# Scores of the new tokens on four column quarters, and cached keys loaded before cached values

**Trace summary.** How to read it: one execution, slowest core, us unless ns; L and a number is a source line. 1 busy time by engine, 2 the same in 40 slices (tenths; PEclk the granted TensorE clock), 3 DMA queues, 4 the chain that set the end, 5 groups by cost and what they waited for, 6 DMA issues and landing times.

```text
span 2058.1 us, 34033 instructions
## 1 busy us (share of the span) xinstructions
PE 1937.7 (94%) x13470; PEld 1852.9 (90%) x13470; DVE 1432.8 (70%) x1630; ACT 830.4 (40%) x1260; POOL 677.6 (33%) x428
## 2 busy tenths in 40 slices
PE   7999999999999999999999999888999998999967
PEld 5988989889889898989999999778999998999967
DVE  4178775787548783787836751869787868777876
ACT  4136412463224632355234421655545444333322
POOL 2222221222212221212223434124545445555473
PEclk9999999999999999999999999889999999999988
DMA  4231213212141111412264434224444454444224
GB/s 149 54 104 53 63 35 96 96 32 73 46 125 45 50 54 56 127 42 73 85 224 126 125 100 149 74 90 139 149 145 143 149 199 132 151 149 144 85 81 166
DMA packets 215870, 215.03 MB, mean 104 GB/s; under 512 B 18851, under 2 KB 168995, under 8 KB 215715
## 3 DMA queue, kind: packets, MB, share of 16 engines
q1 hardware_dynamic: 215714, 212.86, 31.9%
HBM read 148.81 MB, written 64.01 MB: 103 GB/s over the span
## 4 chain that ended last, share of the span: by engine, by line
PE 67%; DVE 15%; ACT 5%; issue 5%; SPq 4%; DMA 3%; POOL 1%; DVEq 0%; POOLq 0%; ACTq 0%
PE psum L596 31%; PE psum L1266 23%; PE psum L986 2%; PE psum L434 2%; DVE arena L1903 1%; DVE arena L1987 1%; SPq L641 1%; PE psum L965 1%; PE psum L976 1%; PE psum L1019 1%; PE psum L1042 1%; SPq L643 1%; PE psum L934 1%; ACT gate_logits L1371 1%; DVE arena L1971 1%
## 5 line engine op out<-in xcount | busy, mean ns | idle before, releaser
L596 PE MATMUL psum<-h_hi,w_hi 128*128 128x352 f32 x1644 | 367.1, 331 | 18.3 <-DVE h_lo L1839 9.2
L596 PE MATMUL psum<-h_hi,w_lo 128*128 128x352 f32 x1548 | 335.2, 324 | 0.0
L596 PE MATMUL psum<-h_lo,w_hi 128*128 128x352 f32 x1548 | 334.2, 324 | 0.0
L408 POOL CAST w_hi<-w_raw 128x1024 fp32r<-128x1024 f32 x60 | 70.6, 1177 | 776.0 <-PE psum L596 757.8
L596 PEld LDWEIGHTS psum<-h_hi,w_hi 128*128 128x128 f32 x1644 | 275.9, 190 | 38.1 <-issue 24.7
L596 PEld LDWEIGHTS psum<-h_hi,w_lo 128*128 128x128 f32 x1548 | 266.5, 189 | 0.0
L596 PEld LDWEIGHTS psum<-h_lo,w_hi 128*128 128x128 f32 x1548 | 263.8, 189 | 0.0
L1903 DVE SCALAR_TENSOR_TENSOR arena<-arena,conv_w_now 128x1024 f32<-128x1024 f32 x120 | 164.9, 1374 | 2.6
L410 POOL TENSOR_TENSOR w_lo<-w_raw,w_hi 128x1024 fp32r<-128x1024 f32 x60 | 162.5, 2708 | 4.8
L1428 ACT ACTIVATE arena<-psum 128x128 f32<-128x128 f32 (+7 forms) x64 | 41.5, 649 | 138.6 <-PE psum L976 138.6
L1936 DVE TENSOR_TENSOR_SCAN arena<-arena 128x128 f32<-128x128 f32 (+7 forms) x64 | 92.7, 1448 | 2.2
(11 more groups left out here) (427 smaller groups left out, 4929.9 us busy)
## 6 DMA issues: line engine op xcount, KB each, us to landing
w_raw<-in_w_in SPq DMA_DIRECT2D x60, 512.0 KB, 3.9
w_raw<-in_w_ff SPq DMA_DIRECT2D x80, 256.0 KB, 3.9
hid_d<-h_lo_plain SPq DMA_DIRECT2D x14, 1056.0 KB, 4.2
g_d<-gate_logits SPq DMA_DIRECT2D x24, 528.0 KB, 3.0
gates<-g_d SPq DMA_DIRECT2D x24, 528.0 KB, 3.6
x_again<-hid_d SPq DMA_DIRECT2D x46, 264.0 KB, 3.4
h_lo_plain<-hid_d SPq DMA_DIRECT2D x36, 264.0 KB, 3.0
h_hi_plain<-in_w_ff SPq DMA_DIRECT2D x36, 256.0 KB, 5.6
```

Source lines behind the costliest of these rows:

```text
L408: pool.tensor_copy(wh[:, s, :, :], raw[:, s, :, :]).then_inc(w_hi_set, 1)
L596: mm = pe.matmul(ps[:, b0 + g, 0:GW], w[:, k, :], x[:, k, g * GW:(g + 1) * GW], start=(k == 0 and w is w_hi and x is xh), stop=(k == kt - ...
```

**Starting point.**

| what | before |
|---|---|
| median of 3 runs | 2054.58 us (2048.99 to 2055.4) |
| span of the profiled execution | 2058.1 us |
| TensorE products busy | 1937.7 us (94%) |
| TensorE weight loads busy | 1852.9 us (90%) |
| VectorE busy | 1432.8 us (70%) |
| ScalarE busy | 830.4 us (40%) |
| GpSimd busy | 677.6 us (33%) |
| share of the chain that ended last | PE 67%, DVE 15%, ACT 5%, issue 5%, SPq 4%, DMA 3% |

**Task.**

```python
def _sb_block(q, k, v, bias, q_pos, k_pos):
    z = jnp.einsum('bhqd,bhkd->bhqk', q, k) * (SB_HEAD_DIM ** -0.5) + bias[None, :, None, None]
    mask = k_pos[None, :] < q_pos[:, None]
    log_beta = jax.nn.log_sigmoid(z)
    log_rest = jnp.where(mask, jax.nn.log_sigmoid(-z), 0.0)
    tail = lax.cumsum(log_rest, axis=3, reverse=True) - log_rest
    A = jnp.where(mask, jnp.exp(log_beta + tail), 0.0)
    return jnp.einsum('bhqk,bhkd->bhqd', A, v)
...
    k_all = jnp.concatenate([past['k'].astype(dt), kb], axis=1)
    v_all = jnp.concatenate([past['v'].astype(dt), vb], axis=1)
```

**Patch.** The eight score products no longer share 64 rows. Sequence b = 4h + j goes to row quarter j (32 rows, of which 16 are used: h picks the first or second eight), from weights of 32 columns; each quarter adds up two products in place of eight. The copy, mask, clip, cumulative sum and exponentials of the new tokens now cover 128 rows in place of 64, and so do the transposes and the copies behind them. The product with the new keys has 128 columns of weights in place of 64. The values product reads the weights at the new places. In the transfer queue the 16 key pages come first, then the weights of the fourth unit (`load(3)`), then the 16 value pages; keys and values have semaphores of their own, and the values are waited for at step 9.

```diff
@@ sync: group
                 for i in range(NSEQ * NPG):
                     b, g = divmod(i, NPG)
                     sp.dma_start(ksv[:, b, g, :], dr["kcT"][...]).then_inc(ks_in.sem, 16)
+                load = lambda jj: load_unit2(sp, PRE + jj, p, cols_of(jj, p, more))
+                load(3)
+                for i in range(NSEQ * NPG):
+                    b, g = divmod(i, NPG)
                     sp.dma_start(vsv[:, b, g, :], dr["vc"][...])
-                                 ...then_inc(ks_in.sem, 16)
+                                 ...then_inc(vs_in.sem, 16)
...
-                load(3)
                 wait_apart(sp, staged.at(p, -3))
@@ tensor: sample_scores
-                ks_in.wait(pe, p, 32 * NSEQ * NPG)
+                ks_in.wait(pe, p, 16 * NSEQ * NPG)
                 q_pad.wait(pe, p, 1)
                 z_read.wait(pe, p, 4)
                 for b in range(NSEQ):
-                    pe.matmul(ps[0:64, 4, 0:PAST], A(A_QPAD + 64 * b, 64), ksv[:, b, :],
-                              start=(b == 0), stop=(b == NSEQ - 1))
-                pe.matmul(ps[0:64, 4, PAST:SBK], A(A_QFULL, 64), kT[:, TP:T], start=True, stop=True)\
+                    h, j = divmod(b, 4)
+                    pe.matmul(ps[32 * j:32 * j + 32, 4, 0:PAST], A(A_QPAD + 32 * b, 32), ksv[:, b, :],
+                              start=(h == 0), stop=(h == 1))
+                pe.matmul(ps[:, 4, PAST:SBK], A(A_QFULL, P), kT[:, TP:T], start=True, stop=True)\
                     .then_inc(zs_ready.sem, 1)
@@ tensor: sample_turn
-                    pe.transpose(ps[:, 6, 64 * j:64 * j + 64], A(A_ZS + P * j, P, slice(0, 64)), ident[0:64, 0:64])
-                pe.transpose(ps[0:SM, 6, 128:192], A(A_ZS + PAST, SM, slice(0, 64)), ident[0:64, 0:64])\
-                    .then_inc(ts_done.sem, 1)
+                    pe.transpose(ps[:, 6, P * j:P * j + P], A(A_ZS + P * j, P), ident)
+                pe.transpose(ps[0:SM, 6, 2 * P:3 * P], A(A_ZS + PAST, SM), ident).then_inc(ts_done.sem, 1)
@@ tensor: unit_with_values
                 ats_ready.wait(pe, p, 1)
-                pe.matmul(ps[:, 6, 256:320], vtok[0:SM, 8, :], ats[0:SM, 2, :], start=True, stop=False,
-                          skip_group_check=True)
+                vs_in.wait(pe, p, 16 * NSEQ * NPG)
+                pe.matmul(ps[:, 6, 384:448], vtok[0:SM, 8, :], atn, start=True, stop=False, skip_group_check=True)
...
-                            mm = pe.matmul(ps[:, 6, 256 + 8 * b:264 + 8 * b], vsv[:, b, page, :],
-                                           ats[:, page, 8 * b:8 * b + 8], start=False,
+                            at = 32 * (b % 4) + 8 * (b // 4)
+                            mm = pe.matmul(ps[:, 6, 384 + 8 * b:392 + 8 * b], vsv[:, b, page, :],
+                                           ats[:, page, at:at + 8], start=False,
```

More of the change, by code:

```diff
@@ L84 @@
 A_Z, A_L, A_AT = (0, 1024, 2048), (3072, 4096), 5120
-A_KS, A_VS, A_QPAD, A_QFULL, A_VT, A_ZS, A_LS, A_ATS = 6144, 8192, 10240, 10816, 10880, 12032, 12320, 12608
+A_KS, A_VS, A_QPAD, A_QFULL, A_VT, A_ZS, A_LS, A_ATN = 6144, 8192, 10240, 10512, 10880, 12032, 12320, 12608
 A_OB, A_U, A_US, A_ACC = 12832, 13888, 14944, 15216
@@ L281, in build @@
         prev_in = S("conv_prev_in", 16)
-        ks_in = S("cache_in", 32 * NSEQ * NPG)
+        ks_in = S("keys_in", 16 * NSEQ * NPG)
         z_ready, z_read = S("z_ready", NSET), S("z_read", 2 * NSET)
@@ L310, in build @@
         kd_turned, kdt_staged = S("kd_turned", 1), S("kdt_staged", 1)
-        s0_in = S("state_in", 16)
+        vs_in = S("values_then_state_in", 16 * (NSEQ * NPG + 1))
+        s0_in = Signal(vs_in.sem, vs_in.per, 16 * NSEQ * NPG)
         u_done, s_ready = S("chunk_update", 1), S("states_ready", 1)
@@ L642, in group @@
                                  .rearrange("a d t -> (a d) t")).then_inc(ks_in.sem, 16)
+                load = lambda jj: load_unit2(sp, PRE + jj, p, cols_of(jj, p, more))
+                load(3)
+                for i in range(NSEQ * NPG):
+                    b, g = divmod(i, NPG)
                     sp.dma_start(vsv[:, b, g, :], dr["vc"][bass.ds(page[i], 1), :, bass.ds(p * P, P)]
-                                 .rearrange("a t d -> (a t) d")).then_inc(ks_in.sem, 16)
-                load = lambda jj: load_unit2(sp, PRE + jj, p, cols_of(jj, p, more))
+                                 .rearrange("a t d -> (a t) d")).then_inc(vs_in.sem, 16)
                 following = lambda jj: load_unit2(sp, PRE + PER + jj, p, cols_of(jj, p + 1, True)) if more else None
@@ L951, in _ @@
             vsv = A(A_VS, 2048).rearrange("p (b g n) -> p b g n", b=NSEQ, g=NPG)
-            ats = A(A_ATS, 192).rearrange("p (g n) -> p g n", g=3)
+            ats = A(A_LS, 256).rearrange("p (g n) -> p g n", g=NPG)
+            atn = A(A_ATN, 128).rearrange("p (j h c) -> p h j c", j=4, h=4)[0:SM, 0:2, :, :]
             def scores(p, q):
@@ L1458, in group @@
                         zs_ready.wait(act, p, 1)
-                        act.activation(A(A_ZS, SBK, slice(0, 64)), ps[0:64, 4, 0:SBK], IDN, bias=sbp[0:64, 2:3])\
+                        act.activation(A(A_ZS, SBK), ps[:, 4, 0:SBK], IDN, bias=sbp[:, 2:3])\
                             .then_inc(zs_read.sem, 1)
                     if s == 5:
-                        l = A(A_LS, SBK, slice(0, 64))
+                        l = A(A_LS, SBK)
                         es_ready.wait(act, p, 1)
@@ L1467, in group @@
                         args_ready.wait(act, p, 1)
-                        z = A(A_ZS, SBK, slice(0, 64))
+                        z = A(A_ZS, SBK)
                         act.activation(z, z, ACT.Exp).then_inc(as_ready.sem, 1)
@@ L1471, in group @@
                         ts_done.wait(act, p, 1)
-                        act.activation(A(A_ATS, 128), ps[:, 6, 0:128], ACT.Copy)
-                        act.activation(A(A_ATS + 128, 64, slice(0, SM)), ps[0:SM, 6, 128:192], ACT.Copy)\
+                        act.activation(A(A_LS, 256), ps[:, 6, 0:256], ACT.Copy)
+                        act.activation(A(A_ATN, P, slice(0, SM)), ps[0:SM, 6, 256:384], ACT.Copy)\
                             .then_inc(ats_ready.sem, 1)
@@ L1487, in group @@
                             ins = act.activation(ar[r, A_OB + TP:A_OB + T].rearrange("p (b q) -> p b q", b=NSEQ),
-                                                 ps[r, 6, 256:320].rearrange("p (b e q) -> p b e q", b=NSEQ, e=2)
+                                                 ps[r, 6, 384:448].rearrange("p (b e q) -> p b e q", b=NSEQ, e=2)
                                                  [:, :, e, :], ACT.Copy)
@@ L1858, in group @@
                 dve.tensor_copy(sbp[:, 2:3], pk[:, bass.ds(p + PK["sample_bias"][0], 1)]).then_inc(now_set.sem, 1)
-                dve.memset(A(A_QPAD, 576), 0.0)
-                ch.link(dve.memset(A(A_QFULL, 64), 0.0))
+                ch.link(dve.memset(A(A_QPAD, 272 + P), 0.0))
                 staged.wait(dve, p, -2)
@@ L1864, in group @@
                     r = slice(DH * e, DH * e + DH)
[L1865 to L1869, removed]
+                    src = qT[r, TP:T].rearrange("p (h j q) -> p h j q", h=2, j=4)
+                    dve.tensor_copy(ar[r, A_QPAD:A_QPAD + 272].rearrange("p (h c) -> p h c", h=2)[:, :, 0:P]
+                                    .rearrange("p h (j c) -> p h j c", j=4)[:, :, :, TS * e:TS * e + TS], src)
+                    ins = dve.tensor_copy(ar[r, A_QFULL:A_QFULL + P].rearrange("p (j h c) -> p h j c", j=4, h=4)
+                                          [:, 0:2, :, TS * e:TS * e + TS], src)
                 ins.then_inc(q_pad.sem, 1)
@@ L1923, in group @@
                     if s == 4:
-                        zs, ls = A(A_ZS, SBK, slice(0, 64)), A(A_LS, SBK, slice(0, 64))
+                        zs, ls = A(A_ZS, SBK), A(A_LS, SBK)
                         zs_read.wait(dve, p, 1)
-                        ch.link(dve.tensor_tensor(zs[:, PAST:], zs[:, PAST:], par("neg_new", 0, SM)[0:64, :], ALU.add))
+                        ch.link(dve.tensor_tensor(zs[:, PAST:], zs[:, PAST:], par("neg_new", 0, SM), ALU.add))
                         dve.tensor_scalar(ls, zs, ZMAX, None, ALU.min).then_inc(es_ready.sem, 1)
@@ L2469 @@
     key = np.arange(SM)
-    neg_new = np.where((r[:, None] // 8 == key[None, :] // TS) & (key[None, :] % TS < r[:, None] % TS), 0.0,
+    of_seq = np.where(r % 32 < 16, r // 32 + 4 * (r % 32 // 8), NSEQ)
+    neg_new = np.where((of_seq[:, None] == key[None, :] // TS) & (key[None, :] % TS < r[:, None] % TS), 0.0,
                        NEG_BIG).astype(f32)
```

**Effect.** Change in run time: -0.62%.

| | before | changed |
|---|---|---|
| median of 5 runs | 2054.58 us (2048.36 to 2057.88) | 2042.75 us (2040.99 to 2046.39) |
| ratio | | 0.9938, 95% interval 0.9925 to 0.9952 |
| span of the profiled execution | 2058.1 us | 2039.2 us |
| TensorE products busy | 1937.7 us | 1923.6 us |
| SPq in the chain that ended last | 4% | 1% |

The kernel became 0.6% faster: 11.8 us by the medians, 12.7 us by the ratio (9.9 to 15.4 us by its interval). Beside the experiments the kernel before ran 17 times, with a median of 2054.45 us; one of these runs, 2163.04 us at a mean granted clock of 0.838, was slow and is left out of the ratios.

What follows compares the result with a forecast made beforehand. TensorE was taken to bound the kernel at the changed step. 4 x (2.1 + 0.9 - 0.2) = 11.2 us, with 85 to 90% let through, some 10 us, gave 2045 us, range 2039 to 2053.

Steps and rivals of the forecast that it cites:

- TensorE bounds the kernel at this step: Projection products run back to back around the new tokens' scores; time saved on TensorE there should move everything behind forward.
- Four quarters overlap as two halves already did: Eight score products of a group: from 3.28 us to 1.1 to 1.2 us, removing 2.1 us a group.
- The floor that was used: Score products' weight loads: not below about 0.06 us a record, 16 records, so more than two rounds' 0.82 us.
- The wait for the last value page goes: TensorE's 3.5 us wait in four groups goes with keys issued first, 0.9 us a group.
- The values, now later in the queue, cost nothing: Values are needed only at step 9, tens of microseconds later, and should cost nothing.
- Wider transposes and a wider load: Added TensorE work: three wider transposes and a wider load, an estimated 0.2 us a group.
- Only 85 to 90% is let through: Part of the 11.2 us is lost where the chain runs through ScalarE late in the attention; some 10 us remain.
- the discount: Letting only 85 to 90% of the 11.2 us through, for the chain's stretch through ScalarE late in the attention.
- The strongest case for the other side: Quarters run serially, wider transposes and copies delay the chain, only the wait is won: about 2057 us; slower overall had 0.04.

**Why the prediction was right.**

The prediction was 2045 us, 10 us below the kernel before, with a range of 2039 to 2053 us. Measured were 2042.75 us against 2054.58 us, ratio 0.9938 (0.9925 to 0.9952), 12.7 us by the ratio.

The main cause is that the eight score products of a group went from 3.28 us to 1.00 us, from their start to the next weight load (from 3.50 us to 1.00 us up to the next product), because four column quarters of the array work at the same time. With the quarters alone, and the transfers in their old order, the kernel took 2045.24 us against 2054.45 us, ratio 0.9962 (0.9949 to 0.9975). With all eight products sent to a single quarter they took 3.57 us. The same holds at an equal granted TensorE clock: five timed runs of the kernel before with a mean clock of 0.984 took 2052.15 to 2055.23 us, the three of the changed kernel with that clock 2040.99 to 2042.75 us.

Point by point:

- *TensorE bounds the kernel at this step, and what it saves moves all behind it forward.* Right. The changed kernel's lead of 4.05 us at the values product (step 9) of the first group was 4.07 us at the end of its attention, and 8.69 us was 8.71 us in the second group. VectorE, which had sat idle for 7.53 us behind the scores of the second group, sat idle for 4.18 us there.
- *Four quarters overlap as two halves already did; the products fall to 1.1 to 1.2 us.* Right in mechanism, and a little long: 1.00 us. The forecast took 2.1 us off a group, and up to the next projection product 2.44 us went (3.68 to 1.24 us). The floor that was used, 0.06 us for each weight load, read from the attention values, is none here: with half the key columns the same 16 loads passed in 0.57 us, 0.036 us each. The time is two rounds of 0.43 us and 0.14 us beside them.
- *The wait for the last value page goes, 0.9 us a group.* Right: with the order alone changed the kernel took 2050.61 us against 2054.45 us, ratio 0.9983 (0.9973 to 0.9993), 3.5 us, and no transfer ended an idle time before the scores. That equals the 3.5 us of idle time that the trace before had put down to the value pages, though the interval reaches from 1.4 to 5.5 us. In part that is luck: the wait changes from one execution to the next, and with the quarters alone it was 1.1 us in two groups.
- *The values, now later in the queue, cost nothing.* Right: TensorE sat idle 1.3 us in four groups before the values product, before the change and after it, and no transfer was named in either trace.
- *Wider transposes and a wider load cost 0.2 us a group.* The size was right, but the cost did not reach the path. From the first projection product behind the scores of the second group to its values product it was 42.13 us before and 42.12 us after. At the transposes themselves (lines 1004 and 1005 before, 1009 and 1010 after) the products take longer: from the product in front of them to the first score product of the prompt behind them (line 965, now 969) it was 0.54 us before and 0.75 us after. Behind those, the projection waits for ScalarE to empty PSUM, and its idle time fell from 0.31 to 0.15 us. Kernel before, then the changed one:

```profile
398.66 0.49 PE L976 MATMUL psum<-params,arena 128*128 128x128 f32 x3
399.20 0.37 PE L965 MATMUL psum<-kT,qT 64*128 64x128 f32 x1
400.06 0.72 PE L596 MATMUL psum<-h_hi,w_hi 128*128 128x352 f32 x3 [0.31 <-ACT gate_logits L1371]
...
389.98 0.49 PE L980 MATMUL psum<-params,arena 128*128 128x128 f32 x3
390.73 0.49 PE L969 MATMUL psum<-kT,qT 64*128 64x128 f32 x4
391.37 0.72 PE L597 MATMUL psum<-h_hi,w_hi 128*128 128x352 f32 x3 [0.15 <-ACT gate_logits L1376]
```

The wider product with the new keys, with the wait in front of its weight load, costs about 0.1 us a group: with all eight products on one quarter it was 3.81 us from their start to the next projection product, against 3.68 us before. This is inside the 1.24 us that the whole change takes there.

- *Only 85 to 90% is let through, since the chain visits ScalarE late in the attention.* This was the step that failed most. In the traces all of it came through; the timed runs alone, with 9.9 to 15.4 us of 13.3, could not tell. That a chain visits another engine for a microsecond did not make that engine a limit: ScalarE works there on what TensorE has just made, and its row at 437.40 us in the second group stood at 428.72 us after the change, 8.68 us earlier, with TensorE's lead of 8.69 us.

Put right, the sum is 4 x 2.44 us for the scores and 3.5 us for the wait: 13.3 us, within the 9.9 to 15.4 us of the ratio's interval. The misses all went one way (the products at 1.1 to 1.2 us, the transposes, the discount), so the forecast of 10 us was low and not right by errors that cancel.

The strongest case for the other side was that the four quarters run one after another, with a time of about 2057 us. The kernel with all eight products on one quarter is near to that case. It took 2053.45 us in a single execution beside 2057.44 us for the kernel before, with the wait gone and the products at 3.57 us. So even then the time did not rise, as far as one execution of each can say.

One difference in the two profiles is not the change's. The profiled executions are 18.9 us apart, the medians 11.8 us. In both, the granted TensorE clock drops to 0.50, its level of 1.2 GHz, for a few microseconds in some of the groups (322.5 to 325.5 us in the kernel before, 798.5 to 801.5 us in the changed one). The stretch behind the small products at the end of the recurrence shows it; columns are the stretch, the engines' busy times, the granted clock, the share of DMA and GB/s. Kernel before, first group:

```profile
322.00:332.00 10.00, 10.00 (x48) 9.04 (x49) 0.00 (x0) 2.31 (x3) 0.00 (x0) 0.83 0.17 50
```

Changed kernel, first and third group:

```profile
318.00:328.00 10.00, 10.00 (x59) 9.04 (x59) 0.00 (x0) 3.94 (x4) 0.00 (x0) 1.00 0.17 50
797.00:807.00 10.00, 10.00 (x50) 9.04 (x50) 0.00 (x0) 2.00 (x3) 0.00 (x0) 0.83 0.19 54
```

Both kernels have the drop, in different groups, and so have all the variants that were run. Where it falls, the same stretch, 16 records of small products and 36 of the projection behind them, takes 9.23 us (564.79 to 574.02 in the kernel before) in place of 7.67 us (809.59 to 817.26 in the same trace), 1.56 us more. The kernel before had it in the first, second and fourth group of its profile, the changed one in the third only. What is explained above is the difference of the medians, not that of the profiles.

**What to carry to other kernels.**

Where several small products have few columns of weights and together keep the array busy one after another, put their outputs on different column quarters: that their work overlaps is worth up to the number of quarters, while narrow weights alone are worth nothing. Look first whether the same kernel already overlaps on halves somewhere; its rate there is a good forecast. When one semaphore counts transfers with different deadlines, split it and issue in order of first use. And give the whole saving to the end when the engine concerned has no idle time at that step and the engines beside it have; a visit of the chain to another engine is not by itself a reason for a discount. What is added just in front of a wait for another engine can vanish in it, as the 0.2 us of the transposes did.

**What the runs showed of the hardware.**

- Eight full 32-bit products of 128 rows, 32 weight columns and 256 moving columns took 1.00 us on four quarters, 2.74 us on two quarters four at a time, and 3.57 us on one. Four quarters were 3.6 times as fast as one. On one quarter a record started every 0.22 us; on four quarters the first four records started within 0.02 us. The Trainium skill, page "TensorE: Matmul & The Clock Gate", section "Why this matters for your kernels", says that small products that are placed in distinct column groups run concurrently, and gives 2.38 times for three of them with 512 moving columns; the trace agrees with that in kind.
- The order 0, 1, 2, 3, 0, 1, 2, 3 of the quarters (1.00 us) and the order 0, 0, 1, 1, 2, 2, 3, 3 (1.02 us) are equally good. With four in a row for one quarter (2.74 us) the first record for the other quarter started 0.89 us after the first of all, when two of the four were done.
- The weight load of the full-width product behind the quarters waited 0.41 us for nothing that the profile names, with four quarters and with one, and 0.20 us when the quarter products had half the columns; before the change, with 64 columns of weights on both sides, no such wait stands there. The Trainium skill, page "TensorEngine Tiling (Array Packing)", section "Key Properties", says that a change of the tiling mode drains TensorE first. The two numbers are consistent with it, since the wait halves with the columns of the products in front. No run isolates it.
